# Scores of the HGRN2 recurrence, levels 0 to 5, computed half by half in two column tiles

## The chip, the cores and the metric

The kernel runs on one core of a Trainium2 chip. The metric is the device time of one execution in microseconds (us). TensorE is called PE here, its weight loads PEld, VectorE DVE, ScalarE ACT, GpSimd POOL and SyncE SP.

## The reference, cut to what matters

One encoder layer: an input projection feeds three token mixers (a short convolution, HGRN2, gated DeltaNet), and their gated sum is projected back. The change lies in HGRN2, called the other recurrence in the kernel (suffix `h`; the DeltaNet parts end in `c`). Its scores are, for a query at token t and a key at token s not later than t:

```python
diff = gc[..., :, None, :] - gc[..., None, :, :]
decay = masked_exp(diff, causal)
scores = jnp.einsum('bhtk,bhtsk,bhsk->bhts', qc, decay, kc)
o = jnp.einsum('bhts,bhsv->bhtv', scores, vc) + jnp.einsum('bhtk,bhkv->bhtv', qi, state)
```

There are 4 heads of 128 key and 128 value channels and 2048 tokens. The decay differs from channel to channel, so it can't be taken out of the sum over k at once.

## The kernel before, in words

The program runs in stages: normalisation, input projection (`project`), both recurrences (`recur`), and merging (`merge`). Only `recur` and the last lines of `project` on POOL are touched. `recur` walks over 16 windows of 128 tokens (`win`, loop variable `w`, `v = w + 1`), each engine by its own loop, in an order that is written out by hand; semaphores (`wait(engine, w, name, k)`) tie the loops together.

For each head and window the 128 x 128 matrix of scores, keys on partitions and queries along columns, is built in seven levels. At level l the tokens are cut into blocks of 2b, b = 2^l; the level gives the scores of keys in a block's left half with queries in its right half, their decay split at the block's middle. POOL makes differences of the decays (`differences`), ACT their exponentials (`level_exp`), DVE multiplies them with keys and queries into `kql` (`level_kq`; `pair_kq` for level 0), PE multiplies `kql` by itself into a bank `HB` (`scores`), and DVE puts the wanted blocks into `A`. Level 0 (`pair_scores`) writes all 128 columns of `A` and masks them by `pairs`, the identity and the level's mask; levels 1 to 4 are placed by a predicated copy under the mask `masks["upper"]`, level 5 by two copies, level 6 by one (`level_pred`). `products_ho` multiplies `A` with the values, and its result is squared, normalised and stored.

PE does levels 0 to 4 (lines 1856 and 1865) with 128 columns of weights: keys and queries of a whole window are loaded, and the queries of the right halves (64 columns, at level 0 all 128) stream through. Level 5 (line 1861) loads 64 columns that `level_kq` has laid together. Level 6 (line 1858) needs only one 64 x 64 block. Each of these f32 products is made in two passes by PE, a weight load and a stream each, so four heads are eight passes.

On PE the scores stand between steps of the DeltaNet recurrence. In a middle window the order is: `products_kq` (L1805), `scores` 0, `decays_from_start` (L1782), `level_w` 5 (L1887), `scores` 1, `level_z` 5 (L1906), `scores` 2, `level_w` 6 (L1885), `scores` 3, `level_z` 6 (L1903), `scores` 4, `products_e` (L1920), `scores` 5, `products_o` of the first four heads (L1936, L1937), `scores` 6, `products_o` of the others, then the states and norms. On DVE the work on the scores is interleaved with a forward substitution (`substitute`, L2272 and L2275) whose matrix `X` comes back from DRAM by a DMA; `unit_diagonal` (L2260) is the first instruction that waits for it. On ACT `inverses_out` (L2137, L2138) takes the substitution's result, after `square_c` of the first four heads (L2124).

Before the loop there is a prologue, in which POOL makes `pairs` (L1733) and DVE clears the two states (L2402, L2403).

Of the kernel before, what the change touches and what calls it, by code (L numbers as in the profile page):

```python
# [82 lines left out]
def free_ap(ap, offset, dims):  # L83

    return bass.AP(ap.tensor, ap.offset + offset, [list(ap.ap[0])] + [list(x) for x in dims])
# [419 lines left out]
SUB = 1 << BASE  # L505

# [11 lines left out]
def project(nc, dm, io, keep, front, h_dram, s_dram, y_dram, g_dram):  # L518
# [78 lines left out]
    with ExitStack() as c:  # L597
# [108 lines left out]
        with nc.Block() as block:  # L706
# [134 lines left out]
            def _(pool):  # L841
# [30 lines left out]
                fill_masks(pool, front["masks"], masks_set, masks_cut)  # L872

# [629 lines left out]
def recur(nc, dm, io, keep, front, lead, s_dram, y_dram):  # L1503
# [16 lines left out]
    with ExitStack() as c:  # L1520
# [21 lines left out]
        egh, qe, ke, A = sb("egh", [P, H, P]), sb("qe", [P, HOP]), sb("ke", [P, H, P]), sb("A", [P, H, P])  # L1542
# [6 lines left out]
        def count(**each):  # L1549

            for n, k in each.items():
# [7 lines left out]
              h_exp=8, h_inv=1, e_h=1, e_ready=2, kht_ready=1, sqh_ready=1, sqc_ready=2, rnh_ready=2, rnc_ready=4, x_banked=1, x_ready=1, xt_ready=1)  # L1559
# [29 lines left out]
        with nc.Block() as block:  # L1589
# [76 lines left out]
            def _(pool):  # L1666
# [66 lines left out]
                tt(pairs, keep["ident"][:], masks["upper"][:, 0, :], ALU.add).then_inc(pairs_set, 1)  # L1733
# [29 lines left out]
            def _(pe):  # L1763
# [77 lines left out]
                def scores(w, l):  # L1841
                    if l == 0:
                        wait(pe, w, "h_kq", 2)
                        wait(pe, w - 1, "sqh_ready", 1)
                        wait(pe, w - 1, "t1h_ready", 1)
                    else:
                        wait(pe, w, "h_kq", l + 2)
                        if l == 1:
                            wait(pe, w - 1, "y_h", 1)
                        else:  # L1850
                            wait(pe, w, "h_pred", l - 1)
                    for h in range(H):
                        cut = slice(h * P, (h + 1) * P)
                        a, b = (kql[:, 0, cut], kql[:, 1, cut]) if l == 0 else (kql[:, l % 2, cut], kql[:, l % 2, cut])
                        if l == 0:
                            x = mm(HB[0][:, h, :], a, b, start=True, stop=True)
                        elif l == LEVELS - 1:
                            x = mm(HB[l % 2][0:P // 2, h, 0:P // 2], a[:, 0:P // 2], b[:, P // 2:P], start=True, stop=True)
                        elif l == LEVELS - 2:
                            blocks = lambda at: kql[:, l % 2, at + h * P // 2:at + (h + 1) * P // 2]  # L1860
                            x = mm(HB[l % 2][0:P // 2, h, 0:P // 2], blocks(0), blocks(HOP // 2), start=True, stop=True)
                        else:

                            n = 1 << l
                            x = mm(HB[l % 2][:, h, 0:P // 2].rearrange("p (a b) -> p a b", b=n), a,
                                   free_ap(kql[:, l % 2, :], h * P + n, [[2 * n, P // (2 * n)], [1, n]]), start=True, stop=True)
                    x.then_inc(sems["m_hs"], 1)
# [96 lines left out]
                def products_ho(w):  # L1964
                    wait(pe, w, "qe_ready", 1)
                    wait(pe, w, "hv_ready", 1)
                    wait(pe, w, "h_pred", 7)
                    wait(pe, w - 1, "hs_done", 4)
# [78 lines left out]
            def _(act):  # L2047
# [73 lines left out]

                def square_c(w, g):
                    wait(act, w, "m_o", g + 1)
                    fn(four(sqc, g), M[2 + g][:], ACT.Square).then_inc(sems["sqc_ready"], 1)  # L2124
# [50 lines left out]
                for w in range(win):  # L2175
# [28 lines left out]
                    square_c(w, 0)  # L2204
                    if v < win:
                        inverses_out(v)
# [13 lines left out]
            def _(dve):  # L2220
# [73 lines left out]
                def pair_scores(w):  # L2294
                    wait(dve, w - 1, "m_ho", 1)
                    wait(dve, w, "m_hs", 1)
                    tt(A[:], HB[0][:], free_ap(pairs, 0, [[0, H], [1, P]]), ALU.mult).then_inc(sems["h_pred"], 1)

                def level_kq(w, l):
# [5 lines left out]
                    apart = lambda t: t.rearrange("p (a n b) -> p n a b", a=2, b=b)  # L2305
                    tt((apart if l == LEVELS - 2 else shape)(kql[:, l % 2, :]), kq, shape(growth(l)), ALU.mult).then_inc(sems["h_kq"], 1)

                def level_pred(w, l):
                    wait(dve, w, "h_pred", l)
                    wait(dve, w, "m_hs", l + 1)  # L2310
                    if l == LEVELS - 1:
                        nc.vector.tensor_copy(A[0:P // 2, :, P // 2:P], HB[l % 2][0:P // 2, :, 0:P // 2]).then_inc(sems["h_pred"], 1)
                    elif l == LEVELS - 2:
                        n = 1 << l
                        nc.vector.tensor_copy(A[0:n, :, n:2 * n], HB[l % 2][0:n, :, 0:n])
                        nc.vector.tensor_copy(A[2 * n:3 * n, :, 3 * n:P], HB[l % 2][n:2 * n, :, n:2 * n]).then_inc(sems["h_pred"], 1)
                    else:
                        n = 1 << l
                        blocks = lambda at, step, heads: free_ap(at, 0, [[heads, H], [step, P // (2 * n)], [1, n]])
                        pred(blocks(A[:, 0, n:P], 2 * n, P), blocks(masks["upper"][:, l, n:P], 2 * n, 0).bitcast(I32),  # L2320
# [82 lines left out]
                nc.vector.memset(SH[:], 0.0).then_inc(zeroed, 1)  # L2403
                keys(1)
                level_kq(0, 1)
                dve.wait_ge(pairs_set, 1)
# [5 lines left out]
                dve.wait_ge(zeroed, 4)  # L2412
# [400 lines left out]
def hybrid_trunk(nc, io, out):  # L2813
# [5 lines left out]
    with ExitStack() as c:  # L2819
# [14 lines left out]
        with ExitStack() as f:  # L2834
# [3 lines left out]
            begun = {"qk": work[:, 0:2, :], "spare": heads(work[:, 2:4, :]), "dec": heads(t3[:]), "later": fresh[:, 0:P], "pairs": fresh[:, P:2 * P],  # L2838
# [43 lines left out]
```

## Time and profile before

| | |
|---|---|
| median of 3 runs | 2794.36 us (2793.24 to 2797.0) |
| span of the profiled execution | 2792.7 us |
| busy: PE, PEld | 2707.8 us (97%), 2263.1 us (81%) |
| busy: DVE, ACT, POOL | 1839.4 us (66%), 1241.5 us (44%), 1462.6 us (52%) |
| mean granted clock of PE | 0.988 of full |

The span runs from the first to the last instruction of one execution; what lies around it in the runs is 0.5 to 4.3 us. The profiled execution's own time is not given besides its span. The recurrences take the stretch from about 1635 to 2245 us. The view of the chain that ended last covers the merging only, so the recurrence is read from its timeline: a row begins with the start in us, then the time it took, the engine, the line, the operation and its tiles, and in brackets how long the engine had been idle and what ended that.

### The profile page before, as it was taken

To read this page: it belongs to the slowest core of one execution; us is meant where nothing else is said; L and a number is where in the kernel's file an instruction comes from. 1 tells how busy PE (TensorE), PEld (TensorE's weight loads), DVE (VectorE), ACT (ScalarE), POOL (GpSimd) and SP (SyncE) were. 2 spreads that over 40 slices of the span, in tenths; PEclk is the share of its full clock that TensorE was granted. 3 is DMA by queue.
4 is the path that set the end of the run, shared out by engine and by line. 5 is a ranking of instruction groups with operands and counts; after the bars stand their busy time and mean duration, and the time that the engine had idled before them with its cause. 6 is when DMAs were issued, how large, how long until landed. Compare 5 with 4: busy or idle time off the path is not lost. (4 is left out here: it accounts for less than half of the span.)

```text
span 2792.7 us, 39243 instructions
## 1 busy us (share of the span) xinstructions
PE 2707.8 (97%) x14071; PEld 2263.1 (81%) x14071; DVE 1839.4 (66%) x2869; ACT 1241.5 (44%) x2153; POOL 1462.6 (52%) x1127
## 2 busy tenths in 40 slices
PE   7999999999997999999999979999999998999999
PEld 5788888888886888888887868888888877888887
DVE  7777777772338778777833368878888864445353
ACT  7444444444444444343445446655556543222221
POOL 0555555555445455555555466667777545353541
PEclk9999999999999999999999989999999999999999
DMA  6333333333453433332343356655566566555562
GB/s 191 98 114 88 109 109 93 108 106 95 117 155 117 125 101 100 98 113 84 113 131 96 106 147 157 156 130 137 129 155 157 138 202 220 165 182 173 174 179 73
DMA packets 537000, 366.03 MB, mean 131 GB/s; under 512 B 65526, under 2 KB 469096, under 8 KB 536808
## 3 DMA queue, kind: packets, MB, share of 16 engines
q1 hardware_dynamic: 536808, 363.52, 45.8%
q8 instruction: 114, 1.87, 0.3%
q14 instruction: 78, 0.64, 0.1%
HBM read 251.27 MB, written 112.20 MB: 130 GB/s over the span
## 5 line engine op out<-in xcount | busy, mean ns | idle before, releaser
L849 POOL TENSOR_TENSOR w_low<-w_raw,w_high 128x512 fp32r<-128x512 f32 x479 | 687.0, 1440 | 635.1 <-ACT w_high L957 635.1
L887 PE MATMUL p_x<-h_high,w_high 128*128 128x512 f32 x1280 | 501.4, 392 | 14.3 <-ACT u L1139 9.9
L887 PE MATMUL p_x<-h_low,w_high 128*128 128x512 f32 x1280 | 499.5, 390 | 0.0
L887 PE MATMUL p_x<-h_high,w_low 128*128 128x512 f32 x1280 | 499.3, 390 | 0.0
L957 ACT ACTIVATE w_high<-w_raw 128x512 fp32r<-128x512 f32 x479 | 296.4, 626 | 250.5 <-PE p_z L887 141.3
L887 PEld LDWEIGHTS p_x<-h_high,w_high 128*128 128x128 f32 x1280 | 241.1, 188 | 68.3 <-ACT u L1139 12.0
L887 PEld LDWEIGHTS p_x<-h_high,w_low 128*128 128x128 f32 x1280 | 241.0, 188 | 50.3 <-issue 0.5
L887 PEld LDWEIGHTS p_x<-h_low,w_high 128*128 128x128 f32 x1280 | 241.0, 188 | 50.4
L887 PE MATMUL p_z<-h_high,w_high 128*128 128x512 f32 x640 | 249.1, 389 | 0.0
L887 PE MATMUL p_z<-h_high,w_low 128*128 128x512 f32 x640 | 249.0, 389 | 0.0
L887 PE MATMUL p_z<-h_low,w_high 128*128 128x512 f32 x640 | 249.0, 389 | 0.0
L1248 DVE TENSOR_TENSOR c_raw<-p_z,u 128x512 f32<-128x512 f32 x72 | 49.8, 691 | 233.5 <-PE p_x L887 179.7
L2612 POOL TENSOR_TENSOR m_wo_low<-m_wo_raw_lead,m_wo_high 128x512 fp32r<-128x512 f32 x86 | 117.5, 1367 | 164.1 <-ACT m_wo_high L2716 164.0
L849 POOL TENSOR_TENSOR w_low<-w_s,w_high 128x512 fp32r<-128x512 f32 x80 | 114.8, 1435 | 100.7 <-ACT w_high L957 100.1
L1699 POOL TENSOR_TENSOR dx<-hin 128x256 f32<-128x256 f32 x112 | 76.7, 685 | 138.4 <-ACT hx L2091 120.0
L2759 DVE TENSOR_TENSOR w_raw<-b_o,ring 128x512 f32<-128x512 f32 x96 | 65.7, 690 | 121.3 <-PE b_o L2661 96.4
L1264 DVE SCALAR_TENSOR_TENSOR ring<-c_raw,cols,ring 128x512 f32<-128x512 f32 x128 | 142.3, 1111 | 4.5
L2661 PE MATMUL b_o<-m_yh,m_wo_high 128*128 128x512 f32 x512 | 138.1, 392 | 6.6 <-ACT m_yh L2707 5.5
L887 PEld LDWEIGHTS p_z<-h_high,w_high 128*128 128x128 f32 x640 | 120.1, 188 | 25.5 <-DVE c_raw L1248 0.4
L887 PEld LDWEIGHTS p_z<-h_low,w_high 128*128 128x128 f32 x640 | 120.1, 188 | 24.9
L887 PEld LDWEIGHTS p_z<-h_high,w_low 128*128 128x128 f32 x640 | 120.1, 188 | 24.9
L2661 PE MATMUL b_o<-m_yh,m_wo_low 128*128 128x512 f32 x512 | 137.8, 391 | 0.9 <-POOL m_wo_low L2612 0.9
(340 smaller groups left out, 5954.4 us busy)
## 6 DMA issues: line engine op xcount, KB each, us to landing
w_raw<-in_w_in_dram SPq DMA_DIRECT2D x160, 512.0 KB, 5.2
branch_scratch<-ring SPq DMA_DIRECT2D x176, 256.0 KB, 5.2
gate_scratch<-ring SPq DMA_DIRECT2D x96, 256.0 KB, 6.0
ring<-gate_scratch SPq DMA_DIRECT2D x96, 256.0 KB, 3.9
hin<-branch_scratch SPq DMA_DIRECT2D x16, 1280.0 KB, 11.7
zin<-branch_scratch SPq DMA_DIRECT2D x16, 1024.0 KB, 7.4
m_wo_raw_lead<-in_w_out_c_dram SPq DMA_DIRECT2D x43, 256.0 KB, 3.0
xin<-in_x_dram SPq DMA_DIRECT2D x16, 512.0 KB, 4.0
```

The lines of the kernel that those rows point to most:

```text
L849: nc.gpsimd.tensor_tensor(wl(j), place(p, j), wh(j).bitcast(F32), ALU.subtract).then_inc(low, 1)
L887: x = nc.tensor.matmul(to[:], w(j)[:, k, :], h[:, j, k, :], start=(opens and k == 0 and a == 0), stop=(k == HK - 1 and a == 2), skip_group ...
L957: fn(wh(j), place(p, j), ACT.Copy).then_inc(high, 1)
L1248: tt(of_unit(p, 1, 1), Z[p % 2][:], u3[:], ALU.add).then_inc(c22, 1)
L1264: link(stt(out, src, w, out, ALU.mult, ALU.add))
L1699: tt(free_ap(dx[:, l % 2, :], 0, halves), left, mid, ALU.subtract)
L2612: tt(wl[:, u % SLOTS, :, :], wraw(u), raw(wh[:, u % SLOTS, :, :]), ALU.subtract).then_inc(w_low, 1)
L2661: x = nc.tensor.matmul(bank, w[:, u % SLOTS, k, :], y(4 * i + k), start=(i < 3 and k == 0 and a == 0), stop=(i != 2 and k == 3 and a == 2))
L2759: tt(to, bank, gt[:, b, :], ALU.mult).then_inc(gated, 1)
```

## The change

For levels 0 to 5 each half of a window (64 tokens; `HALF`) is multiplied by itself only. The weights are the 64 columns of one half, and the result goes to the 64 partitions of that half: the first half's product uses the columns of PE that write partitions 0 to 63, the second's those that write 64 to 127. A level is thus 8 products (16 passes) of 64 columns of weights, with 64 columns that stream at level 0 and 32 at levels 1 to 5. Level 5 has lost its own form and its own layout of `kql`.

The results are gathered in a new tile `near` of 64 columns a head: DVE's multiplication at level 0 has 256 elements a partition where it had 512, its predicated copies at levels 1 to 4 have 128 where they had 256, and level 5 is one predicated copy of 128 in place of two copies. ACT then copies `near` into the two diagonal blocks of `A` (`near_scores`, two instructions of 64 x 256 a window); level 6 still goes to `A` directly. The lower left block of `A` is cleared once by DVE. `products_ho` waits for ACT's copies too, and DVE's `pair_scores` waits for those of the window before where it waited for `products_ho`.

The masks of the second half are copied under the columns of the first half by POOL at the end of `project`; `pairs` has 64 columns and is made by DVE in two instructions instead of by POOL in one.

```diff
@@ project, POOL @@
                 fill_masks(pool, front["masks"], masks_set, masks_cut)
+
+                upper = front["masks"]["upper"]
+                nc.gpsimd.tensor_copy(upper[HALF:P, 0:LEVELS - 1, 0:HALF], upper[HALF:P, 0:LEVELS - 1, HALF:P])
...
@@ recur, POOL @@
                 log_decays(1)
-                tt(pairs, keep["ident"][:], masks["upper"][:, 0, :], ALU.add).then_inc(pairs_set, 1)
...
@@ recur, PE: scores @@
                         a, b = (kql[:, 0, cut], kql[:, 1, cut]) if l == 0 else (kql[:, l % 2, cut], kql[:, l % 2, cut])
-                        if l == 0:
-                            x = mm(HB[0][:, h, :], a, b, start=True, stop=True)
-                        elif l == LEVELS - 1:
-                            x = mm(HB[l % 2][0:P // 2, h, 0:P // 2], a[:, 0:P // 2], b[:, P // 2:P], start=True, stop=True)
-                        elif l == LEVELS - 2:
-                            blocks = lambda at: kql[:, l % 2, at + h * P // 2:at + (h + 1) * P // 2]
-                            x = mm(HB[l % 2][0:P // 2, h, 0:P // 2], blocks(0), blocks(HOP // 2), start=True, stop=True)
-                        else:
-
-                            n = 1 << l
-                            x = mm(HB[l % 2][:, h, 0:P // 2].rearrange("p (a b) -> p a b", b=n), a,
-                                   free_ap(kql[:, l % 2, :], h * P + n, [[2 * n, P // (2 * n)], [1, n]]), start=True, stop=True)
+                        if l == LEVELS - 1:
+                            x = mm(HB[l % 2][0:HALF, h, 0:HALF], a[:, 0:HALF], b[:, HALF:P], start=True, stop=True)
+                            continue
+                        n = 1 << l
+                        for rows in (slice(0, HALF), slice(HALF, P)):
+                            if l == 0:
+                                x = mm(HB[0][rows, h, 0:HALF], a[:, rows], b[:, rows], start=True, stop=True)
+                            else:
+                                x = mm(HB[l % 2][rows, h, 0:HALF // 2].rearrange("p (a b) -> p a b", b=n), a[:, rows],
+                                       free_ap(kql[:, l % 2, :], h * P + rows.start + n, [[2 * n, HALF // (2 * n)], [1, n]]), start=True, stop=True)
...
@@ recur, PE: products_ho @@
                     wait(pe, w, "h_pred", 7)
+                    wait(pe, w, "near_out", 2)
...
@@ recur, ACT @@
+                def near_scores(w):
+
+                    wait(act, w, "h_pred", LEVELS - 1)
+                    wait(act, w - 1, "m_ho", 1)
+                    for rows in (slice(0, HALF), slice(HALF, P)):
+                        fn(A[rows, :, rows], near[rows, :, :], ACT.Copy).then_inc(sems["near_out"], 1)
...
                     square_c(w, 0)
+                    near_scores(w)
                     if v < win:
                         inverses_out(v)
...
@@ recur, DVE @@
                 def pair_scores(w):
-                    wait(dve, w - 1, "m_ho", 1)
+                    wait(dve, w - 1, "near_out", 2)
                     wait(dve, w, "m_hs", 1)
-                    tt(A[:], HB[0][:], free_ap(pairs, 0, [[0, H], [1, P]]), ALU.mult).then_inc(sems["h_pred"], 1)
+                    tt(near[:], HB[0][:, :, 0:HALF], free_ap(pairs, 0, [[0, H], [1, HALF]]), ALU.mult).then_inc(sems["h_pred"], 1)
...
                     if l == LEVELS - 1:
-                        nc.vector.tensor_copy(A[0:P // 2, :, P // 2:P], HB[l % 2][0:P // 2, :, 0:P // 2]).then_inc(sems["h_pred"], 1)
-                    elif l == LEVELS - 2:
-                        n = 1 << l
-                        nc.vector.tensor_copy(A[0:n, :, n:2 * n], HB[l % 2][0:n, :, 0:n])
-                        nc.vector.tensor_copy(A[2 * n:3 * n, :, 3 * n:P], HB[l % 2][n:2 * n, :, n:2 * n]).then_inc(sems["h_pred"], 1)
+                        wait(dve, w - 1, "m_ho", 1)
+                        nc.vector.tensor_copy(A[0:HALF, :, HALF:P], HB[l % 2][0:HALF, :, 0:HALF]).then_inc(sems["h_pred"], 1)
                     else:
                         n = 1 << l
-                        blocks = lambda at, step, heads: free_ap(at, 0, [[heads, H], [step, P // (2 * n)], [1, n]])
-                        pred(blocks(A[:, 0, n:P], 2 * n, P), blocks(masks["upper"][:, l, n:P], 2 * n, 0).bitcast(I32),
+                        blocks = lambda at, step, heads: free_ap(at, 0, [[heads, H], [step, HALF // (2 * n)], [1, n]])
+                        pred(blocks(near[:, 0, n:HALF], 2 * n, HALF), blocks(masks["upper"][:, l, n:HALF], 2 * n, 0).bitcast(I32),
                              blocks(HB[l % 2][:, 0, :], n, P)).then_inc(sems["h_pred"], 1)
...
                 nc.vector.memset(SH[:], 0.0).then_inc(zeroed, 1)
+                nc.vector.memset(A[HALF:P, :, 0:HALF], 0.0).then_inc(zeroed, 1)
                 keys(1)
                 level_kq(0, 1)
-                dve.wait_ge(pairs_set, 1)
+                for rows in (slice(0, HALF), slice(HALF, P)):
+                    tt(pairs[rows, :], keep["ident"][rows, rows], masks["upper"][rows, 0, 0:HALF], ALU.add).then_inc(pairs_set, 1)
+                dve.wait_ge(pairs_set, 2)
                 pair_scores(0)
```

Two places show what stands where. On PE, a middle window from `level_w` 5 to `scores` 5 (`b_h` is the bank `HB`, `b_g` a bank of DeltaNet; the shape is the result's, x4 or x8 the number of products), before:

```order
L1887 MATMUL b_g<-T,w_raw 128x64 x8
L1865 MATMUL b_h<-kql 128x64 x4
L1906 MATMUL b_g<-R,W 64x64 x8
L1865 MATMUL b_h<-kql 128x64 x4
L1885 MATMUL b_g<-T,w_raw 64x64 x8
L1865 MATMUL b_h<-kql 128x64 x4
L1903 MATMUL b_g<-R,W 64x64 x8
L1865 MATMUL b_h<-kql 128x64 x4
L1920 MATMUL b_g<-r,R 128x128 x8
L1861 MATMUL b_h<-kql 64x64 x4
```

and the same rows of the changed kernel:

```order
L1889 MATMUL b_g<-T,w_raw 128x64 x8
L1867 MATMUL b_h<-kql 64x32 x8
L1908 MATMUL b_g<-R,W 64x64 x8
L1867 MATMUL b_h<-kql 64x32 x8
L1887 MATMUL b_g<-T,w_raw 64x64 x8
L1867 MATMUL b_h<-kql 64x32 x8
L1905 MATMUL b_g<-R,W 64x64 x8
L1867 MATMUL b_h<-kql 64x32 x8
L1922 MATMUL b_g<-r,R 128x128 x8
L1867 MATMUL b_h<-kql 64x32 x8
```

No step changes its place; the five rows of scores have twice the products, each of a quarter of the area (at level 5 of half of it). On ACT, the piece around the new copies (`sqc` is `square_c`, `XI` and `XT` are `inverses_out`), in the changed kernel:

```order
L2123 ACTIVATE e<-b_g 128x512 x2
L2134 ACTIVATE sqc<-b_m 128x512
L2130 ACTIVATE A<-near 64x4x64 x2
L2147 ACTIVATE XI<-b_m 64x256
L2148 ACTIVATE XT<-b_m 64x256
L2134 ACTIVATE sqc<-b_m 128x512
```

The copies stand ahead of `XI`; nothing else on ACT has moved.

## Rows read from the trace of the kernel before

**Rows 1.** Page, part 1: busy us (share of span) and instructions.
```profile
PE 2707.8 (97%) x14071; PEld 2263.1 (81%) x14071; DVE 1839.4 (66%) x2869; ACT 1241.5 (44%) x2153; POOL 1462.6 (52%) x1127
```

**Rows 2.** Windows: busy us of each engine in two stretches, then granted clock, DMA.
```profile
1900.00:2000.00 100.00, 98.72 (x758) 86.49 (x758) 81.70 (x235) 60.66 (x116) 66.15 (x60) 0.98 0.59 147
1857.00:1864.00 7.00, 6.64 (x35) 6.12 (x34) 4.84 (x19) 2.15 (x4) 7.00 (x5) 0.51 0.00 0
```

**Rows 3.** Timeline, weight loads of a middle window: start, us, line, x passes.
```profile
2113.25 1.08 PEld L1856 LDWEIGHTS b_h<-kql 128*128 128x128 f32 x8
2114.24 0.76 PEld L1782 LDWEIGHTS b_m<-la_t,ones_r 128*128 128x128 f32 x4
2115.05 1.99 PEld L1887 LDWEIGHTS b_g<-T,w_raw 128*128 128x128 f32 x16
2116.96 0.97 PEld L1865 LDWEIGHTS b_h<-kql 128*128 128x128 f32 x8
2118.00 1.01 PEld L1906 LDWEIGHTS b_g<-R,W 128*64 128x64 f32 x16
2119.07 0.97 PEld L1865 LDWEIGHTS b_h<-kql 128*128 128x128 f32 x8
2120.11 1.01 PEld L1885 LDWEIGHTS b_g<-T,w_raw 128*64 128x64 f32 x16
2121.39 0.97 PEld L1865 LDWEIGHTS b_h<-kql 128*128 128x128 f32 x8 [0.27 <-DVE kql L2306]
2122.43 1.00 PEld L1903 LDWEIGHTS b_g<-R,W 64*64 64x64 f32 x16
2123.50 0.97 PEld L1865 LDWEIGHTS b_h<-kql 128*128 128x128 f32 x8
2124.38 1.87 PEld L1920 LDWEIGHTS b_g<-r,R 128*128 128x128 f32 x16
2126.37 0.54 PEld L1861 LDWEIGHTS b_h<-kql 128*64 128x64 f32 x8
2126.98 0.30 PEld L1936 LDWEIGHTS b_m<-qg,S 128*128 128x128 f32 x2
```

**Rows 4.** Groups by line: xcount, busy us, mean ns of one, idle before.
```profile
L1906 PEld LDWEIGHTS b_g<-R,W 128*64 128x64 f32 x256 | 16.2, 138 | 1.1
```

**Rows 5.** Tile A: duration ns min/median/max, first and last start, forms.
```profile
L2320 DVE COPY_PREDICATED A<-w_raw,b_h x64: 408/422/749, 1662.7 to 2232.4; 128x256 f32<-128x256 int32 x64
L2297 DVE TENSOR_TENSOR A<-b_h,fresh x16: 677/678/680, 1650.4 to 2224.1; 128x512 f32<-128x512 f32 x16
L2315 DVE COPY A<-b_h x16: 271/272/279, 1674.0 to 2234.9; 32x128 f32<-32x128 f32 x16
```

**Rows 6.** Timeline, DVE in the same window.
```profile
2118.94 0.55 DVE L2338 STREAM_TRANSPOSE T<-b_g 32x128 f32<-32x128 f32 x2
...
2120.67 0.67 DVE L2306 TENSOR_TENSOR kql<-hin,b_m 128x512 f32<-128x512 f32 x1
...
2123.74 0.74 DVE L2347 COPY R<-b_g 64x256 f32<-64x256 f32 x2
```

**Rows 7.** Waits, 1700 to 2230 us: in total, times, longest.
```profile
DVE X L2260 <- DMA X<-an_scratch: 9.0, 9, 2.0
```

**Rows 8.** Timeline, weight loads where X came late.
```profile
1856.58 1.27 PEld L1865 LDWEIGHTS b_h<-kql 128*128 128x128 f32 x8 [1.05 <-DVE kql L2306]
1858.40 3.49 PEld L1920 LDWEIGHTS b_g<-r,R 128*128 128x128 f32 x16 [0.54 <-DVE R L2347]
```

**Rows 9.** Timeline, ACT around the place of the new copies.
```profile
2131.82 0.38 ACT L2137 ACTIVATE XI<-b_m 64x256 f32<-64x256 f32 x1 [2.15 <-DVE b_m L2275]
```

**Rows 10.** Timeline, first instruction of POOL in the recurrences.
```profile
1633.89 0.65 POOL L1699 TENSOR_TENSOR dx<-hin 128x256 f32<-128x256 f32 x1 [7.75 <-SPq L1647]
```

**Rows 11.** Timeline, weight loads in the prologue.
```profile
1650.58 1.78 PEld L1865 LDWEIGHTS b_h<-kql 128*128 128x128 f32 x8 [7.87 <-DVE kql L2306]
```

**Rows 12.** Timeline, DVE in the prologue.
```profile
1644.45 0.48 DVE L2403 MEMSET SH<- 128x512 f32 x1
```

More of the change, by code:

```diff
@@ L505 @@
 SUB = 1 << BASE
+HALF = P // 2
 def whole_blocks(d, heads):
@@ L1541, in recur @@
         hx_inv = sb("hx_inv", [P, HOP])
-        egh, qe, ke, A = sb("egh", [P, H, P]), sb("qe", [P, HOP]), sb("ke", [P, H, P]), sb("A", [P, H, P])
+        egh, qe, ke = sb("egh", [P, H, P]), sb("qe", [P, HOP]), sb("ke", [P, H, P])
+        A, near = sb("A", [P, H, P]), sb("near", [P, H, HALF])
         vht, kht, sqh, SH = (sb(n, [P, H, P]) for n in ("vht", "kht", "sqh", "SH"))
@@ L1558, in recur @@
         count(rn_ready=4, dec_ready=2, eg_ready=2, vt_ready=2, kt_ready=1, hv_ready=1, w_ready=2 * levels,
-              h_exp=8, h_inv=1, e_h=1, e_ready=2, kht_ready=1, sqh_ready=1, sqc_ready=2, rnh_ready=2, rnc_ready=4, x_banked=1, x_ready=1, xt_ready=1)
+              h_exp=8, h_inv=1, e_h=1, e_ready=2, kht_ready=1, sqh_ready=1, sqc_ready=2, near_out=2, rnh_ready=2, rnc_ready=4, x_banked=1, x_ready=1, xt_ready=1)
         count(sq_ready=1, la_ready=2, db_ready=1, dm_ready=1, dx_ready=8, qg_ready=1, ks_ready=1, qe_ready=1, ke_ready=1)
@@ L2304, in level_kq @@
                     shape = lambda t: t.rearrange("p (n a b) -> p n a b", a=2, b=b)
-                    apart = lambda t: t.rearrange("p (a n b) -> p n a b", a=2, b=b)
-                    tt((apart if l == LEVELS - 2 else shape)(kql[:, l % 2, :]), kq, shape(growth(l)), ALU.mult).then_inc(sems["h_kq"], 1)
+                    tt(shape(kql[:, l % 2, :]), kq, shape(growth(l)), ALU.mult).then_inc(sems["h_kq"], 1)
                 def level_pred(w, l):
@@ L2411, in _ @@
                 dve.wait_ge(cols, 2)
-                dve.wait_ge(zeroed, 4)
+                dve.wait_ge(zeroed, 5)
                 for w in range(win):
@@ L2837, in hybrid_trunk @@
             heads = lambda t: t.rearrange("p a (b n) -> p (a b) n", n=P)
-            begun = {"qk": work[:, 0:2, :], "spare": heads(work[:, 2:4, :]), "dec": heads(t3[:]), "later": fresh[:, 0:P], "pairs": fresh[:, P:2 * P],
+            begun = {"qk": work[:, 0:2, :], "spare": heads(work[:, 2:4, :]), "dec": heads(t3[:]), "later": fresh[:, 0:P], "pairs": fresh[:, P:P + HALF],
                      "ak": raw0[:, 0, :, :], "aq": raw0[:, 1, :, :], "kin": raw1[:, 1, :, :],
```

## Prediction

> **What bounds the kernel now.** First the page's busy times: PE has work for 97% of the span, DVE 66%, ACT 44% [rows 1]. Only the recurrences are touched, so next the windows over them: between 1900 and 2000 us PE is busy 98.7 of 100 us, DVE 81.7, ACT 60.7 [rows 2]. PE's busy time can hide short stalls, so third the timeline of its weight loads in one middle window, read from start to start [rows 3]. From L1865 at 2123.50 to L1920 at 2124.38 eight passes take 0.88 us, 0.110 us each: that is a pass with 128 columns of weights, whether 64 or 128 columns stream. The sixteen loads of L1906 take 1.01 us, one alone 138 ns [rows 3, 4], so half-width passes follow each other after (1.01 - 0.138)/15 = 0.058 us. Changing the width costs as well: L1865 ahead of L1906 takes 1.04 us in place of 0.88 (0.16 more), and L1906 ahead of L1865 takes 1.07 in place of 16 x 0.058 = 0.93 (0.14 more).
>
> With these three prices most of the rows are explained, so PE is what limits a window, with two exceptions. Level 3 of the scores (2121.39) starts 3.39 us after L1906 (2118.00) and not as soon as PE is free; the load waited 0.27 us for DVE's `kql` [rows 3]. DVE's chain there is the transposes of L2338, the copies of L2342 and `kql` L2306, which ends at 2121.34 [rows 6]. The other is `X`: in nine of the fourteen middle windows DVE waits for its DMA, 9.0 us together and 2.0 at most [rows 7], and level 4 and L1920 come late by as much; one such place shows a wait of 1.05 us on PE [rows 8].
>
> **The change part by part.** PE, levels 0 to 4: before 8 x 0.110 = 0.88 us a level, now 16 passes. No row shows half-width passes that alternate between two column tiles. The nearest is L1906, same width, one tile: 0.058 each, 0.93 a level. The bounds: 0.029, if loads for two tiles run side by side, and 0.058 + 0.15 x 7/16 = 0.12, if each of a level's seven changes of tile costs as much as a change of width. I take 0.058, since 64 columns take 0.058 and 128 take 0.110: the pass follows the columns that are loaded, and the change loads as many as before. The 32 columns that stream are shorter than the load.
>
> By steps of the window in rows 3:
> - Level 0 now stands between full-width neighbours at half width: 0.16 + 0.93 + 0.14 = 1.23 us where 0.99 stood (2113.25 to 2114.24): +0.24.
> - L1887 and level 1: 0.16 + 0.93 in place of 1.04, +0.05. Level 1, L1906, level 2 and L1885 then share a width and have no change between them.
> - L1906 to level 3: PE would need 3 x 0.93 = 2.79 us, but DVE's chain doesn't begin its second transpose before L1906 is done, and none of its instructions gets shorter. 3.39 us stay, and what PE saves in changes of width is waited away. A gain of up to 0.2 us is left for the shorter predicated copy ahead of the chain; I take 0.
> - Level 3, L1903, level 4: L1903 loads a 64 x 64 block, and I take it as another width: 3 x (0.93 + 0.14) = 3.21 us where 2.99 stood (2121.39 to 2124.38): +0.22. If it counts as the same width, 2.79 are left to PE, and the next limit is DVE: the first copy of L2347 ends some 0.37 us after 2123.74, now 0.26 earlier, so about -0.2 instead.
> - Level 5: 0.93 + 0.14 where 0.61 stood (2126.37 to 2126.98): +0.46. It was half-width already and now loads twice as much. Nothing hides this; L1936 stands behind it on PE.
>
> Together +0.97 us in a window where X is in time. X is fixed by DeltaNet's keys, which come before level 0. Where X is late, the +0.24, +0.05 and +0.22 vanish in that wait, DVE's predicated copy of level 3 behind it is 0.13 us shorter, and level 5 stays: about +0.36, allowing for two short waits. Mean of fourteen: (9 x 0.36 + 5 x 0.97)/14 = 0.58, so +8.1 us. The last window has no X (+0.97), the first only levels 3 to 5 (+0.68).
>
> One rule speaks against the width as the price. The Trainium skill, TensorEngine Tiling (Array Packing), Key Properties, says that different tiles can execute weight loads and matmuls in parallel. By it a level would take about 0.46 us. No run here shows two column tiles in turn; the case is the first rival.
>
> DVE: 256 and 512 elements take 422 and 678 ns [rows 5], 1.0 ns an element, so 128 take about 0.29. Level 0 saves 0.26 us, levels 1 to 4 0.13 each, level 5 two copies of 272 ns less one of 290, 0.25: 1.0 us a window. PE waits for none of it except behind X, so I count no more.
>
> ACT: two copies of 64 x 256 at 0.38 us (L2137 has this shape, though from PSUM) are some 0.7 us. They wait for level 5's predicated copy and stand ahead of `XI`. ACT was idle for 2.15 us there, waiting for the substitution, most of which DVE does after level 5 [rows 9]. That covers them; without it `XT`, and the states on PE that wait for it, would be 0.7 us late, 10 us in all. Of the other waits, that of `products_ho` ends about 4 us before its turn, and those of DVE on the window before have long ended.
>
> Prologue: POOL's copy of the masks falls into the 7.75 us for which POOL idles at the stage's end [rows 10]. DVE's clearing of `A`, about half of the 0.48 us of 512 columns [rows 12], stands ahead of `kql` of level 1, for which PE waits; level 1 took 1.78 us there at the low clock [rows 11] and needs twice 0.93 now, with two changes of width. DVE's two `pairs` fall into its wait for level 2, and POOL loses one. +0.5 us.
>
> Sum: 8.1 + 0.97 + 0.68 + 0.5 = 10.3, less 0.3 for a shorter tail of DVE in the last window: +10 us. The profiled span of 2792.7 becomes 2802.7; the median of the runs is 1.7 above that span, so 2804.
>
> **Rivals.**
> 1. The two tiles load side by side: 0.029 a pass, 0.46 a level. For it: the products are independent and go to different columns. Against: the cost of a pass followed the columns loaded. Level 0 falls by 0.23 and level 1 by 0.42 us, level 5 comes out even. But the stretch to level 3 is still DVE's chain, and earlier scores only wait longer for X, which was in time by 0.1 us or so in the five free windows. -0.2 us a window, 2792: not slower. It decides from about 0.04 us a pass. Were X no longer late, it would be -0.23 - 0.42 - 0.26 a window, -13 us, 2781.
> 2. Changing the tile stalls PE: 0.12 us a pass, 1.9 us a level, five levels exposed: about +5.5 us a window, 2885. Against: sixteen passes of the same width run without a gap in L1906, but in one tile.
> 3. PE's clock falls oftener. Around 1857 us, after PE had waited 1.05 us between half-size steps, the granted clock was 0.51, the 1.2 GHz level, and the loads of L1920 took 3.49 us in place of 1.87 [rows 2, 3, 8]. The change lengthens the wait before level 3 from 0.27 to about 0.6 us and thins out the products around it. L1920 alone lost 1.6 us; with the steps around it I estimate 2.5 us for a fall, and in seven more windows +18 on the sum, 2822. Against: as many columns stream at levels 1 to 5 as before, over both tiles.
> 4. DVE's relief counts for more than the few tenths above, and the kernel gets faster without rival 1: at most 1.0 us in 15 windows, against the +10: 2789. DVE's 81.7% [rows 2] speaks for it, PE's 98.7% against.
>
> **How the numbers follow.** What a measurement can tell from no change is 0.2%, 5.6 us. Forecast: 0.58; its own range 2799 to 2810, since a gain of 0.2 before level 3 and L1903 without a change of width would take 6 us off; 0.50 of it is slower, 0.08 the same. Rival 1: 0.22, of which 0.10 faster (X in time, or a mixture), 0.12 the same. Rival 2: 0.04, rival 3: 0.11, both slower. Rival 4: 0.05, faster. So faster 0.15, same 0.20, slower 0.65. The range runs from 2787, into rivals 1 and 4, to 2822 of rival 3.
>
> **What would show it.** Right: loads of levels 0 to 5 about 0.058 us apart, level 5 near 1.07 us, 3.39 us still between `level_z` 5 and level 3, DVE 16 us less busy, ACT's new copies inside its idle time, and a period some 0.6 us longer. Wrong: loads of a level closer than 0.04 us (rival 1) or with gaps inside a level (rival 2); further stretches at half clock (3); an unchanged wait of PE for DVE with a shorter period (4).

## The result

The changed kernel takes 2811.55 us in the median of four runs (2806.34 to 2813.6), the kernel before 2793.8 us beside it; the ratio is 1.0059 with a 95% interval of 1.0041 to 1.0078. It is slower by some 17 us (17.75 between the medians, 16.5 by the ratio), where +10 had been forecast. The direction is right, the size is some 7 us short, and the way there is not that of the sum.

### The profile page after: what moved, and what is told of

The parts are those of the page before. It is cut to its first block and busy times, and to the rows that moved or that the text cites. A ratio compares the mean times of both kernels' runs of the same rounds, so it can differ in the third digit from the quotient of the medians.

```text
span 2810.0 us, 40813 instructions
## 1 busy us (share of the span) xinstructions
PE 2698.3 (96%) x14839; PEld 2248.9 (80%) x14839; DVE 1819.7 (65%) x2856; ACT 1251.9 (45%) x2185; POOL 1461.5 (52%) x1127
```

## The profile after

The page's first part of the changed kernel, busy time by engine, answers to [rows 1]:

```profile
PE 2698.3 (96%) x14839; PEld 2248.9 (80%) x14839; DVE 1819.7 (65%) x2856; ACT 1251.9 (45%) x2185; POOL 1461.5 (52%) x1127
```

TensorE has 768 more loads than before and is still busy for 9.5 us *less*. VectorE is relieved by 19.7 us, and the span grew all the same, by 17.3 to 2810.0 us. So TensorE waits more.

The weight loads of a middle window of the changed kernel, timeline (start, us, line, passes), answer to [rows 3]. Line numbers have moved: levels 1 to 5 are L1867, level 0 is L1865, z level 5 is L1908, z level 6 is L1905, L1922 is the product that was L1920:

```profile
1862.22 1.01 PEld L1908 LDWEIGHTS b_g<-R,W 128*64 128x64 f32 x16
...
1865.62 0.55 PEld L1867 LDWEIGHTS b_h<-kql 128*64 128x64 f32 x16 [1.05 <-DVE kql L2316]
1866.21 1.00 PEld L1905 LDWEIGHTS b_g<-R,W 64*64 64x64 f32 x16
1867.28 0.55 PEld L1867 LDWEIGHTS b_h<-kql 128*64 128x64 f32 x16
1868.85 1.86 PEld L1922 LDWEIGHTS b_g<-r,R 128*128 128x128 f32 x16 [1.02 <-DVE R L2354]
1870.83 0.55 PEld L1867 LDWEIGHTS b_h<-kql 128*64 128x64 f32 x16
1871.42 0.30 PEld L1938 LDWEIGHTS b_m<-qg,S 128*128 128x128 f32 x2
...
1873.40 0.54 PEld L1860 LDWEIGHTS b_h<-kql 128*64 128x64 f32 x8
...
1892.96 1.60 PEld L1809 LDWEIGHTS b_m<-work 128*128 128x128 f32 x8
1894.89 0.55 PEld L1865 LDWEIGHTS b_h<-kql 128*64 128x64 f32 x16 [0.33 <-issue]
1895.51 0.76 PEld L1786 LDWEIGHTS b_m<-la_t,ones_r 128*128 128x128 f32 x4
1896.31 1.99 PEld L1889 LDWEIGHTS b_g<-T,w_raw 128*128 128x128 f32 x16
1898.37 0.55 PEld L1867 LDWEIGHTS b_h<-kql 128*64 128x64 f32 x16
1898.83 1.01 PEld L1908 LDWEIGHTS b_g<-R,W 128*64 128x64 f32 x16
```

Sixteen loads of a level take 0.55 us; sixteen of the same width in one tile, L1908, take 1.01. With 138 ns for the last, that is (0.55 - 0.138)/15 = 0.027 us a pass where 0.058 had been taken: the first rival's price. Singly, the starts of these loads come in pairs: the two loads of a pair, one for each tile, start 6 to 7 ns apart, and the pairs 58 ns. So a pass of one tile still costs what it costs in L1908, but both tiles are served at the same time. The 1.05 us ahead of level 3 is the wait on VectorE's chain, and level 3 stands 3.40 us behind z level 5, as before (3.39). This window is 36.61 us long, and only the one behind it is as short among the middle ones.

An earlier window is like most of them, same view:

```profile
1739.83 1.01 PEld L1908 LDWEIGHTS b_g<-R,W 128*64 128x64 f32 x16
...
1743.23 0.55 PEld L1867 LDWEIGHTS b_h<-kql 128*64 128x64 f32 x16 [1.05 <-DVE kql L2316]
1743.82 1.00 PEld L1905 LDWEIGHTS b_g<-R,W 64*64 64x64 f32 x16
1745.96 0.55 PEld L1867 LDWEIGHTS b_h<-kql 128*64 128x64 f32 x16 [1.14 <-DVE kql L2316]
1747.65 3.49 PEld L1922 LDWEIGHTS b_g<-r,R 128*128 128x128 f32 x16 [1.14 <-DVE R L2354]
1751.36 0.94 PEld L1867 LDWEIGHTS b_h<-kql 128*64 128x64 f32 x16 [0.22 <-issue]
1752.36 0.50 PEld L1938 LDWEIGHTS b_m<-qg,S 128*128 128x128 f32 x2
...
1754.95 0.54 PEld L1860 LDWEIGHTS b_h<-kql 128*64 128x64 f32 x8
```

Count from z level 5. Level 4 starts at 6.13 us instead of 5.06: X came late, VectorE's input for level 4 stands behind it. VectorE's timeline shows the wait:

```profile
1745.17 0.07 DVE L2271 MEMSET X<- 64x16 f32 x1 [1.79 <-DMA X<-an_scratch]
```

L1922 then takes 3.71 us to the next start in place of 1.98, level 5 takes 1.00 in place of 0.59, the products of four heads behind it 2.59 in place of 1.98: 2.75 us more by these three steps. The windows view of both (length, busy us and instructions of PE, PEld, DVE, ACT, POOL, then granted clock, DMA share, GB/s) says why; the last two rows are the low stretch itself and the 2.65 us ahead of L1922:

```profile
1739.83:1780.38 40.55, 37.61 (x350) 32.92 (x346) 30.33 (x89) 23.15 (x47) 26.74 (x25) 0.92 0.54 134
1862.22:1898.83 36.61, 34.79 (x350) 30.29 (x347) 30.26 (x89) 23.14 (x47) 26.71 (x25) 1.00 0.60 151
1746.85:1753.67 6.82, 6.02 (x38) 5.74 (x39) 4.58 (x18) 2.03 (x4) 6.82 (x6) 0.50 0.00 0
1745.00:1747.65 2.65, 0.66 (x17) 0.55 (x17) 2.30 (x11) 1.70 (x4) 2.65 (x5) 0.85 0.00 0
```

For 6.82 us the granted clock is at 0.50, the 1.2 GHz level; such a stretch is called a fall here. It begins at 1746.85, within the 2.65 us ahead of L1922, of which TensorE had worked for 0.66. 40.55 - 36.61 = 3.94 us, of which 2.75 are the clock and the other 1.2 X and what follows it.

From the first z level 5 to the last are fifteen windows (the last is some 4 us shorter). First the kernel before over them, then the changed one:

```profile
1663.12:2225.70 562.58, 551.17 (x4359) 487.54 (x4358) 468.17 (x1329) 333.71 (x639) 384.29 (x351) 0.99 0.56 140
```

```profile
1665.02:2245.83 580.81, 542.93 (x5071) 475.06 (x5071) 450.39 (x1313) 342.96 (x669) 384.57 (x351) 0.94 0.54 136
```

+18.2 us, and the rest of the span gives 0.9 of it back. The granted clock was below full in 3 of the 15 windows before and in 12 after (68.3 us at the lower level, 13.7 before). These counts are of one execution each, but the mean clock of the other runs agrees: 0.978 to 0.980 in the four of the changed kernel, 0.985 to 0.991 in 65 of the kernel before beside the experiments. Among those 65 the time goes with the clock: 2790.1 us in the mean of the 17 at 0.990, 2796.5 of the 20 at 0.987 (X may be later in those too; no trace of them is kept). X's wait of [rows 7] nearly doubled, and two waits of TensorE stand beside it (waits, 1700 to 2230 us: total, times, longest), first the kernel before, then the changed one:

```profile
PEld b_h L1865 <- DVE kql L2306: 6.2, 18, 1.0
PEld b_g L1920 <- DVE R L2347: 5.4, 9, 0.9
```

```profile
DVE X L2271 <- DMA X<-an_scratch: 17.8, 12, 2.3
...
PEld b_h L1867 <- DVE kql L2316: 24.8, 24, 1.6
PEld b_g L1922 <- DVE R L2354: 14.3, 14, 1.1
```

Why X is later *against TensorE* is in the long listing: from the key products L1809, behind which X's way through DRAM begins, to z level 5 are now 5.87 us (1892.96 to 1898.83). Before, the same stretch was 6.38 us, to L1906 at 2118.00 [rows 3] from here:

```profile
2111.62 1.60 PEld L1805 LDWEIGHTS b_m<-work 128*128 128x128 f32 x8
```

It is so in every window: 6.37 to 6.38 us before, 5.86 to 5.87 in the changed kernel. Level 0 and 1 save 0.5 us, and X's way doesn't get shorter: from the key products to VectorE's first use of X are 10.7 us before and 10.8 after, in the mean of 14 windows.

## The experiments

The theory: the half-width tiles load side by side, so TensorE is done sooner ahead of levels 3 and 4, waits there, and its clock falls. The rivals: X's wait alone costs the time, or the half-width products do. "Window" is a typical one without a fall; "low" counts the windows out of 15 with a granted clock below full, with the time at the lower level. The three last columns are read from one traced execution; some expectations say 14 falls for the changed kernel where its trace has 12. Beside the experiments the kernel before took 2793.3 to 2794.1 us in the median.

| kernel | time, us | ratio to before (95%) | 15 windows | window | low |
|---|---|---|---|---|---|
| before | 2793.8 | 1 | 562.6 | 36.9 to 38.4 | 3, 13.7 us |
| changed | 2811.55 | 1.0059 (1.0041 to 1.0078) | 580.8 | 36.5 | 12, 68.3 us |
| e1 ones at levels 3, 4 | 2788.34 | 0.9979 (0.9966 to 0.9993) | 559.0 | 36.5 to 38.4 | 2, 6.8 us |
| e11 ones at level 4 | 2783.57 | 0.9964 (0.9950 to 0.9977) | 555.8 | 36.6 to 37.8 | 2, 6.8 us |
| e8 ones at level 3 | 2799.44 | 1.0023 (1.0012 to 1.0035) | 571.9 | 36.6 | 11, 47.8 us |
| e2 half by half | 2803.44 | 1.0034 (1.0020 to 1.0048) | 566.5 | 36.7 to 37.9 | 4, 23.9 us |
| e3 X moved | 2778.23 | 0.9943 (0.9928 to 0.9959) | 547.2 | 36.57 | 6, 20.5 us |
| e7 X moved, ones at level 3 | 2774.75 | 0.9937 (0.9923 to 0.9952) | 543.1 | 36.57 | 0 |
| e9 X moved, half by half | 2779.92 | 0.9960 (0.9946 to 0.9974) | 547.8 | 36.84 | 0 |
| e10 e7 with VectorE padded | 2781.44 | 0.9954 (0.9942 to 0.9967) | 548.5 | 36.89 | 0 |
| e12 e10, half by half | 2786.00 | 0.9976 (0.9966 to 0.9987) | 555.0 | 37.30 | 0 |
| e5 before with ones | 2803.62 | 1.0038 (1.0024 to 1.0052) | 570.7 | 38.38 | 0 |
| e6 before, X moved | 2793.93 | 1.0000 (0.9990 to 1.0009) | 561.0 | 37.63 | 1, 3.4 us |

### Products of ones in the idle places (e1, and the control e5)

TensorE multiplies a tile of ones into columns of the bank that nothing reads, behind the wait for the level before and ahead of the wait for the level's own input (shortened):

```diff
 else:
     wait(pe, w, "h_pred", l - 1)
+    if l in (3, 4):
+        for _ in range(2):
+            mm(HB[l % 2][0:P // 2, :, P // 2:P], keep["ones"][:, 0:P // 2],
+               free_ap(keep["ones"][:], 0, [[0, 4], [1, P // 2]]), start=True, stop=True)
+wait(pe, w, "h_kq", l + 2)        # was ahead of the other waits
```

> The changed kernel with two products of 256 columns of ones put in front of level 3 and two in front of level 4 (behind the wait for the merge before, ahead of the wait for the level's own input; they write columns of the bank that nothing reads). They fill TensorE's idle time before the two levels and add about 0.43 us each where there is none. Theory (the scores' tiles pass side by side, TensorE idles longer before levels 3 and 4, and the granted clock falls to half in nearly every window, which is what costs the time): the stretches of granted clock 0.5 inside the windows go from about 14 to 4 or fewer, the window from z level 5 to z level 5 falls from 38 to 41 us to 36.6 to 37.4, and the time to 2780 to 2797, below the kernel before. Rival 1 (X arrives later against TensorE's work, and this wait costs the time, not the clock): the time stays at 2808 to 2816, VectorE's wait for X at about 17.8 us. Rival 2 (the half-width products themselves are dearer on TensorE): 2812 to 2825, by the added products.

Measured: 2788.34 us, 23 us below the changed kernel and below the kernel before. The fifteen windows of e1, and VectorE's wait for X in it:

```profile
1664.76:2223.77 559.01, 541.16 (x5191) 463.44 (x5191) 449.77 (x1313) 342.70 (x669) 384.28 (x351) 0.99 0.56 141
```

```profile
DVE X L2275 <- DMA X<-an_scratch: 19.0, 11, 3.8
```

X is as late as in the changed kernel (19.0 against 17.8 us). TensorE has *more* to do, and the time is gone with the falls. This is what separates the clock from X: X's wait costs what it costs, but most of the loss came through the clock.

> The kernel before with the same four products of ones in front of levels 3 and 4. Control for the first experiment. Theory: the kernel before has only about four falls of the clock inside the windows, so the products have little to mend there (4 falls at about 2.5 us at the most, 10 us) and cost where the wait before the level was shorter than they are: 2783 to 2800. If the products of ones gave their gain in another way than by the clock (if they made the changed kernel faster by covering something that the kernel before has too), this kernel would gain as much as the changed one does, 15 to 30 us: 2764 to 2779.

Measured: 2803.62, 3.6 us above the theory's upper end. The kernel before loses 10 us by the products of ones, every window is 38.38 us long, although its three falls went as well. In the kernel before, level 3 waits 0.27 us only [rows 3], less than two such products take. So the products give nothing by themselves; they only pay where they keep the clock up.

### Which idle place (e8 and e11)

The same edit with two products ahead of level 3 alone (e8) or of level 4 alone (e11).

> The changed kernel with the two products of ones in front of level 3 alone, X where it was. It asks which of the two idle places makes the clock fall. Theory (either idle place is too little by itself, together they are too much): the falls go from 14 windows to 0 to 4 as with products at both places, and without the two products ahead of level 4, which cost time where X is early, the time is 2782 to 2792. Rival (the idle time at X, before level 4, is what makes the clock fall): the falls stay in 8 to 14 windows and the time is 2800 to 2812.

> The changed kernel with the two products of ones ahead of level 4 alone (behind the merge of level 2, ahead of the wait for level 4's input), X where it was. With products ahead of level 3 alone the lower clock was still seen in 11 windows, and with both places in 2. Theory (the idle time at level 4, where X's wait stands, decides): falls in 0 to 4 windows, 2784 to 2793. Rival (both places count alike, what matters is their sum): falls in 6 to 11 windows, 2796 to 2804, as with level 3 alone.

Measured: e8 2799.44 with falls in 11 windows, e11 2783.57 with falls in 2. The theory of e8, that filling either gap is enough, fell; its rival's time was off by half a microsecond and its count is right. e11's theory had the count right, and its time came out 0.4 us under the range. It is the gap at level 4, behind X, that decides; the one at level 3 has a part in it, since filling it alone took 12 us off the time. X is late in e11 too (waits, as above; 17.8 us in the changed kernel):

```profile
DVE X L2275 <- DMA X<-an_scratch: 16.0, 12, 2.5
```

Counted by windows in which VectorE waited 1 us or more for X, the clock fell in 2 of 5 in the kernel before, 10 of 10 in the changed one, 7 of 7 in e8, but 2 of 7 in e11 and 2 of 8 in e1, in these two where X was latest (2.3 and 2.5 us, 3.5 and 3.8). A window of e11, weight loads, to be held against the one with a fall above:

```profile
1740.87 0.58 PEld L1871 LDWEIGHTS b_h<-kql 128*64 128x64 f32 x16 [1.11 <-issue]
1741.49 1.00 PEld L1909 LDWEIGHTS b_g<-R,W 64*64 64x64 f32 x16
1742.56 0.62 PEld L1857 LDWEIGHTS b_h<-ones 128*64 128x64 f32 x4
1743.05 0.92 PEld L1871 LDWEIGHTS b_h<-kql 128*64 128x64 f32 x16
1744.13 1.86 PEld L1926 LDWEIGHTS b_g<-r,R 128*128 128x128 f32 x16 [0.17 <-DVE R L2358]
```

1.11 us idle ahead of level 3 remain and do no harm here; behind the filled place L1926 runs at full clock, 1.86 us.

### X out of the way (e3), and the same in the kernel before (e6)

```diff
-if more:
-    unit_diagonal(v)
 level_kq(w, 4)
-if more:
-    substitute(v, (14, 13, 12))
 level_pred(w, 3)
 level_128(w)
+if more:
+    unit_diagonal(v)
 level_kq(w, 5)
 level_pred(w, 4)
 if more:
-    substitute(v, (11, 10, 9))
+    substitute(v, (14, 13, 12, 11, 10, 9))
```

On ScalarE, `blocks_in` moves from ahead of `level_exp(w, 5)` to behind it.

> The changed kernel with the diagonal of X, and the three rows of the substitution behind it, moved on VectorE from before level 4's input to behind the copy of level 6 of the other recurrence, and on ScalarE the copy of X behind the exponential of level 5, so that nothing of the scores stands behind the wait for X. Theory (the clock costs the time): VectorE's wait for X falls from 17.8 us to under 4; level 4 comes about 1 us sooner in each window, and the idle time before it is shorter, so that some of the falls of the clock go with it, but not those of level 3: time 2795 to 2806. Rival (the X wait alone is the cost): time 2785 to 2797, and the clock's falls stay as often as they are. Rival (neither): 2809 to 2814.

Measured: 2778.23, 33 us below the changed kernel and under both ranges: I had priced the two effects singly, and this edit takes both away. A window of e3:

```profile
1772.40 1.01 PEld L1908 LDWEIGHTS b_g<-R,W 128*64 128x64 f32 x16
...
1775.80 0.55 PEld L1867 LDWEIGHTS b_h<-kql 128*64 128x64 f32 x16 [1.05 <-DVE kql L2316]
1776.38 1.00 PEld L1905 LDWEIGHTS b_g<-R,W 64*64 64x64 f32 x16
1777.46 0.55 PEld L1867 LDWEIGHTS b_h<-kql 128*64 128x64 f32 x16
1778.04 1.86 PEld L1922 LDWEIGHTS b_g<-r,R 128*128 128x128 f32 x16
```

Level 4 and L1922 follow without a gap; `R` is ready earlier too, since the substitution's first rows no longer stand ahead of it. Six windows still have a stretch of 3.4 us at the lower clock, and each is only 0.65 us longer than its neighbours (37.2 against 36.57).

> The kernel before, with X's diagonal, the substitution's first rows and ScalarE's copy of X moved as in the third experiment; the scores as they were. It asks how much of the 33 us that the move gave the changed kernel belongs to the change's own side effect. Theory (in the changed kernel X's wait stood at 17.8 us and, with the wait before level 3, let the granted clock fall in nearly every window; in the kernel before it stood at 9.0 us and the clock fell in three): the move gives about 9 us for the wait and up to 8 for the three falls: 2777 to 2790, dearer than the changed kernel with the same move by 3 to 12 us (0.2 to 0.4 us a window by the shorter loads, and the last window). Rival (the move is worth the same 30 us to either kernel, and the change by itself costs 15 in some other way): 2759 to 2767.

Measured: 2793.93, the same as the kernel before. Both forecasts are wrong. TensorE's longest wait in e6 says where the gain went:

```profile
PEld b_m L1949 <- ACT XT L2138: 10.2, 14, 1.1
```

The substitution starts later, so its result `XT` is late for the states' products: a wait of 10.2 us, which the kernel before doesn't have, took the place of X's. In the changed kernel VectorE has 1.2 us a window less to do, and there the same move costs little of that kind (2.0 us in e3).

### The remaining falls (e7)

e3 with the two products of ones ahead of level 3.

> The changed kernel with X moved, and two products of ones (0.43 us each) in front of level 3 alone, where TensorE has 1.1 us of idle time. With X moved, six windows still show a stretch of 3.4 us at the lower clock, each 0.6 us longer than its neighbours. Theory: the two products fit into the idle time and take these six falls away: 2771 to 2777, the fastest so far. Rival (what is left of the falls comes from the later stages, or the products push level 3 back): 2778 to 2790.

Measured: 2774.75, no fall in any of the fifteen windows, all middle ones 36.56 to 36.66 us. It is the fastest of all, 18.5 us below the kernel before.

```profile
1663.92:2207.06 543.14, 527.71 (x5132) 452.58 (x5131) 453.27 (x1313) 339.68 (x669) 384.12 (x351) 1.00 0.58 145
```

### What the half-width tiles are worth (e2, e9)

```diff
-for h in range(H):
-    ...
-    for rows in (slice(0, HALF), slice(HALF, P)):
+for rows in (slice(0, HALF), slice(HALF, P)):
+    for h in range(H):
```

> The changed kernel with the order of the products inside a level of scores turned round: first all eight heads of the first half, then all eight of the second, so that neighbours in the queue use the same columns of the array; nothing else is changed. Theory (the two tiles load side by side only because they alternate; 0.55 us for 16 loads): the 16 loads of a level take 0.9 to 1.0 us, which is the 0.058 us a pass of the prediction; a window has 2.0 us more of TensorE work in the six levels, and the granted clock falls less often, since the array is busy longer; time 2795 to 2806, below the changed kernel, near the prediction's 2804. Rival (the products of a level cost the same in either order, being bound by their own loads): loads 0.55 us, time 2809 to 2814. Rival (the X wait costs the time): 2811 to 2820, because products are added and X stays where it is.

Measured: 2803.44, in the theory's range. The weight loads of levels 4 and 5 in it:

```profile
1902.14 0.80 PEld L1867 LDWEIGHTS b_h<-kql 128*64 128x64 f32 x16
1903.58 1.86 PEld L1922 LDWEIGHTS b_g<-r,R 128*128 128x128 f32 x16 [0.64 <-DVE R L2354]
1905.56 0.80 PEld L1867 LDWEIGHTS b_h<-kql 128*64 128x64 f32 x16
```

Turning the order round makes a level dearer by 0.25 us and the kernel *faster* by 8 us: falls in 4 windows instead of 12, X's wait 12.9 us over the recurrences instead of 17.8. From the key products to z level 5 are 6.20 us in it, and X's wait lies with that between those of the changed kernel (5.87, 17.8) and of the one before (6.38, 9.0). The 0.80 is less than the 0.9 to 1.0 forecast, as the loads of the second half begin among the last of the first; within a half they start 58 ns apart.

> The changed kernel with X moved and the products of a level in the order of the second experiment, half by half. There the 16 loads took 0.80 us instead of 0.55. It asks what the side-by-side loading is worth once neither X nor the clock disturbs it. Theory (TensorE's stages set the window's length): 5 levels that are not waiting for VectorE times 0.25 us gives up to 1.2 us a window, less where the next stage waits anyway, so 0.3 to 1.0 us on 14 windows: 2782 to 2792. Rival (the loads are hidden behind other engines' work): 2776 to 2781, as with alternating products. Rival (the slower levels keep the array busier and the clock up, which pays for them): 2770 to 2776.

Measured: 2779.92, 1.7 us above e3 and in the first rival's range, but not for its reason. A window is 36.84 us where 36.57 stood, so the side-by-side loads are worth 0.27 us a window, 3.8 us in 14; e9 has none of e3's six falls, which gives 6 x 0.65 = 3.9 back. Third rival and theory are both true and cancel.

### What VectorE's relief is worth (e10, e12)

```diff
+nc.vector.memset(spare_cols[:], 0.0)                              # ahead of pair_scores
 tt(near[:], HB[0][:, :, 0:HALF], ..., ALU.mult)
...
+if l < LEVELS - 1:                                                # in level_pred
+    nc.vector.memset(spare_cols[:, 0:170 if l < 5 else 230], 0.0) # e12: 0:256, and half by half
```

> The fastest kernel so far (X moved, two products of ones ahead of level 3; 36.57 us a window) with VectorE's relief taken back: a memset of a tile that nobody reads ahead of the selection of the pairs (256 columns, 0.27 us) and ahead of the merges of levels 1 to 5 (170 to 230 columns, some 0.2 us each), 1.2 us a window as in the kernel before. It asks what makes up the 1.06 us by which a window of the changed kernel is shorter than one of the kernel before once X is moved in both (36.57 against 37.63). Theory (the prediction's price of VectorE's relief, nothing, was wrong where X is out of the way: the substitution ends on VectorE and TensorE waits for its result, 0.8 us a window in the kernel before): the window comes back to 37.2 to 37.6 us and the time to 2784 to 2790. Rival (the gain is TensorE's own, by the side-by-side loads): the window stays at 36.6 to 36.8 and the time at 2774 to 2779.

Measured: 2781.44, between the two; a window of 36.89, +0.32. VectorE's busy time rose by 14.5 us against e7 (1836.8 in the first part of its page, 1822.3 in e7's), 0.9 us a window. TensorE's wait for `XT` (1700 to 2230 us), e7 first, then e10:

```profile
PEld b_m L1955 <- ACT XT L2152: 3.2, 14, 0.3
```

```profile
PEld b_m L1956 <- ACT XT L2153: 8.0, 14, 1.0
```

The relief does reach the path here, by `XT`, but a third of it only.

> Both of the last two reversals at once, on the kernel with X moved and the two products of ones ahead of level 3: the products of a level half by half (alone 36.84 us a window where 36.57 stood, +0.27), and memsets on VectorE (alone 36.89, +0.32, for 0.9 us of VectorE; here 256 columns at every place, so that the whole 1.24 us that the change took off VectorE are back). It asks whether the two together make up the 1.06 us by which the kernel before, with X moved, is longer (37.63). Theory (two causes on one chain: TensorE gives the scores later and VectorE hands the substitution on later, so they add, and what is then left is the width of the loads): 37.15 to 37.4 us a window, 2783 to 2790. Rival (they cover each other, the later of the two counts): 36.9 to 37.05, 2779 to 2783. Rival (they are all of it): 37.5 to 37.7, 2790 to 2796.

Measured: 2786.00 and 37.30 us a window, +0.73 on e7: the two add, as the theory had it (0.27 for the order; the wider memsets put 1.1 us a window on VectorE, some 0.4 at e10's price). 0.33 us are left to e6's 37.63. They would be the width of the loads and the changes of width; no run took these apart.

## Why the prediction came out as it did

- **The price of a pass: wrong, and the step that failed.** The sum took 0.058 us for half-width passes that alternate between tiles; the trace shows 0.027 in the mean, and even half by half (e2) it is (0.80 - 0.138)/15 = 0.044. The argument "the pass follows the columns that are loaded" was read from loads in one tile and holds there: L1908 still costs 0.058, and so does each tile of the scores. That two tiles take their loads at the same time was what the sum left out. The Trainium skill, TensorEngine Tiling (Array Packing), Key Properties, says that different tiles can execute weight loads and matmuls in parallel; the trace agrees, 0.55 against 1.01 us for sixteen. So +0.24 and +0.46 us a window were not there: level 0 costs 0.92 us, with the 0.30 by which L1809 ahead of it has grown, where the sum had 1.23 and before 0.99; level 5 costs 0.59 where it had 1.07. The stretch from level 3 to L1922 does take 3.23 us in the first window shown, near the 3.21 of the sum, but 1.02 of it are the wait for `R`; in e3, with `R` in time, it is 2.24.
- **The first rival: mechanism true, time wrong.** It had the loads at 0.029 and added that "earlier scores only wait longer for X", for -0.2 us a window. In windows with neither X nor a fall it was -0.4: 36.5 against 36.9 us. It left out what TensorE's clock does when it waits longer.
- **The third rival: its condition came true, on other grounds.** It was given 0.11 and seven more falls on top of dearer products. Nine more windows had one, for the opposite reason: the products became *cheaper*. The wait ahead of level 3, which it named, did grow, from 0.27 to 1.05 us, but with that gap filled 11 windows still fell (e8). Its 2.5 us a fall were well sized: 2.75 in the window shown, 25.0/10 = 2.5 in the mean from e11 to the changed kernel.
- **X: counted as cover, not as a cost.** The sum let "the +0.24, +0.05 and +0.22 vanish in that wait", which took the wait as given. That TensorE gains on X by 0.5 us, and so finds it late oftener (17.8 against 9.0 us), was in the first rival and not in the sum.
- **What held.** The 3.39 us to level 3 (3.40). VectorE's 16 us less (19.7). ScalarE's copies inside its idle time: they take 0.41 us each, `XI` behind them still waits 19.6 us for VectorE in 14 windows. The loads of a level show no gap where the tile changes, so the second rival fell.
- **VectorE's relief.** Worth nothing on the path as it stood, as forecast; worth 0.32 us for each 0.9 once X is out of the way (e10).

So +17 came near +10 by a different route: that the direction came out right was luck, since the term behind it wasn't there, and the range held by its width, which the third rival had set. The ledger by runs, over the fifteen windows of one execution each: before to e6 -1.6 (X moved alone); e6 to e7 -17.8 (the change itself, with neither X nor the clock against it; the products of ones are in it); e7 to e11 +12.6 (X back in the way, with two falls, and the products of ones at level 4 in place of 3); e11 to the changed kernel +25.0 (the falls, less what the products of ones cost). Together +18.2. e11's traced execution was 4.2 us above its median; by the medians the last two are +8.8 and +28.0. The parts depend on the order in which they are taken, since X's wait is also what opens the gap in which the clock falls. That the falls cost the time is shown by e1 and e11, that X's wait opens the decisive gap by e3 and e8. That X is later because TensorE reaches z level 5 sooner is read from the traces, e2's between the two; no run changed that stretch alone.

## What to carry to other kernels

When a stage on the bounding engine gets cheaper in front of a wait that something else fixes, price the wait that grows, and what the engine's clock does in it, before counting the gain. Here 0.5 us less work in a window cost 1.2 us, until the transfer was taken out of the scores' way: then the same change was worth 17.8 us over the recurrences. A product of constants put into the gap is a cheap test of whether the clock is the cost, since it adds work and takes away nothing but the idle time; where the gap was shorter than the products, it cost 10 us (e5).

## What the runs showed of the hardware

- Loads of 64 columns for the two halves of the array run side by side, pairs 58 ns apart, as single loads of one half are; sixteen take 0.55 us in turn, 0.80 half by half, 1.01 in one half.
- A kernel can get faster by more work on its busiest engine: e1 adds four products a window to the changed kernel and e11 two, and they save 23 and 28 us.
- The same stretch at the lower clock costs very differently: 2.75 us of 6.8 in the changed kernel, 0.65 of 3.4 in e3, where the steps behind L1922 otherwise wait 0.77 us for ScalarE's `e` and 0.21 for `XT`, and so part of it is made good.
